# All weight casts issued in the front stage, none in the attention stage

### Which function is being tuned?

```python
# x (8, 4096, 1024); D_FF = 2816; the weights are float32
n = rms_norm(h, attn_norm_g)
q, k, v, xr, gr = split(n @ w_in)
y_attn = diff_attention(q, k, v, lam, rel_bias, subln_g, lambda_init)   # 4 heads, two softmaxes each
y_lru = bidirectional_rglru_group(xr, gr, ...)      # conv, gates, forward and backward scan
h = h + concatenate([y_attn, y_lru]) @ w_out        # w_out  (1024, 1024)
n2 = rms_norm(h, ffn_norm_g)
h = h + (silu(n2 @ w_gate) * (n2 @ w_up)) @ w_down  # w_gate, w_up (1024, 2816), w_down (2816, 1024)
return rms_norm(h, final_norm_g)
```

### Which lines change?

The 46 casts keep their order (out, gate, up, down), but all are begun by GpSimd in the front, after the gating products of unit m: two each after units 2 to 5, one each after units 6 to 21, three each after units 22 to 27, and four after unit 28. The attention begins none, and GpSimd no longer waits there for the key steps that paced them. The 22 casts of w_down now count on two semaphores, one for each half of the FFN columns (12 and 10 pieces), and SyncE waits for a half before its first load of that half.

```diff
--- before.py
+++ after.py
@@ -287,8 +287,10 @@
     for m in range(4 * NB):
         for d in range(2):
             gated(m, d)
-        if 4 <= m < 4 + 2 * FRONT_CASTS and m % 2 == 0:
-            cast(k, pool, (m - 4) // 2)
+        n = m - FRONT_CASTS_FROM
+        if 0 <= n < len(FRONT_CASTS):
+            for piece in range(sum(FRONT_CASTS[:n]), sum(FRONT_CASTS[:n + 1])):
+                cast(k, pool, piece)
 
 
 def pe_front(k, pe):
@@ -611,8 +613,10 @@
 
 CASTS = [("out", r) for r in range(DC)] + [("gate", r) for r in range(DC)] + [("up", r) for r in range(DC)] + \
         [("down", r) for r in range(FC)]
-FRONT_CASTS = 11
-CAST_AT, CAST_EVERY = 26, 4
+
+
+FRONT_CASTS_FROM = 2
+FRONT_CASTS = [2] * 4 + [1] * 16 + [3] * 6 + [4]
 
 
 def cast(k, pool, n):
@@ -620,7 +624,8 @@
     what, r = CASTS[n]
     src, dst = {"out": (k.w_out_d, k.w_out_b), "gate": (k.w_gate_d, k.w_gate_b), "up": (k.w_up_d, k.w_up_b),
                 "down": (k.w_down_d, k.w_down_b)}[what]
-    pool.dma_start(out=dst[r * P:(r + 1) * P, :], in_=src[r * P:(r + 1) * P, :]).then_inc(k.d_cast[what], 16)
+    done = k.d_cast_down[r >= F0[1]] if what == "down" else k.d_cast[what]
+    pool.dma_start(out=dst[r * P:(r + 1) * P, :], in_=src[r * P:(r + 1) * P, :]).then_inc(done, 16)
 
 
 
@@ -750,8 +755,10 @@
             for what in LOADS:
                 n = load(i, *what)
                 yield k.at[k.last[n - WR]] if n >= WR else 60 + 10 * n
-                if i == 0 and what in (("out", 0, 0), ("gate", 0), ("up", 0), ("down", 0, 0, 0)):
-                    sp.wait_ge(k.d_cast[what[0]], 16 * (FC if what[0] == "down" else DC))
+                if i == 0 and what in (("out", 0, 0), ("gate", 0), ("up", 0)):
+                    sp.wait_ge(k.d_cast[what[0]], 16 * DC)
+                if i == 0 and what[0] == "down" and what[2:] == (0, 0):
+                    sp.wait_ge(k.d_cast_down[what[1]], 16 * FH[what[1]])
                 if n >= WR:
                     sp.wait_ge(k.s_ffn, k.last[n - WR] + 1)
                 if what[0] == "out":
@@ -850,13 +857,7 @@
     pool.memset(k.mhalf[:], -0.5).then_inc(k.s_eps, 1)
     n = norms()
     due = next(n)
-    piece = FRONT_CASTS
     for g in range(k.end):
-        if g >= CAST_AT and (g - CAST_AT) % CAST_EVERY == 0 and piece < len(CASTS):
-            if g > LAG:
-                pool.wait_ge(k.s_pv, g - LAG)
-            cast(k, pool, piece)
-            piece += 1
         v = min(g // NT, NU) - 1
         if v >= 0 and g == close_step(v) + 3:
             rstd_heads(v)
@@ -1352,7 +1353,8 @@
             return st.enter_context(nc.psum_tensor("ps_" + name, list(shape), dt))
 
         k.d_prm, k.d_lam, k.d_wbd, k.d_rel, k.d_gv = sem("d_prm"), sem("d_lam"), sem("d_wbd"), sem("d_rel"), sem("d_gv")
-        k.d_cast = {what: sem("d_cast_" + what) for what in ("out", "gate", "up", "down")}
+        k.d_cast = {what: sem("d_cast_" + what) for what in ("out", "gate", "up")}
+        k.d_cast_down = [sem("d_cast_down%d" % i) for i in range(2)]
         k.s_dve0, k.s_act0, k.s_gvm, k.s_gv, k.s_zero = sem("dve_const"), sem("act_const"), sem("gv_mm"), sem("gv"), sem("zeros")
         k.d_win = {what: sem("d_win" + what) for what in COLS}
         k.d_xt = [sem("d_xt%d" % i) for i in range(XT)]
```

### What does the profiler show before the change?

The page is one execution under the profiler, slowest core; times in us unless marked ns, Lnnn a source line. Parts: engine busy times, 40 slices in busy tenths (PEclk is TensorE's granted clock), DMA queues, the critical chain, the costliest instruction groups (busy, mean ns, idle before and its releaser), DMA issues.

```text
span 2601.3 us, 49872 instructions; the slowest of 8 cores (2582.2 to 2601.3 us)
## 1 busy us (share of the span) xinstructions
PE 2353.8 (90%) x17046; PEld 1221.6 (47%) x17046; DVE 1265.5 (49%) x1804; ACT 1625.2 (62%) x1959; POOL 237.3 (9%) x381
## 2 busy tenths in 40 slices
PE   6988984849899999999999999999999999999898
PEld 2433432525455445554555555445545554555443
DVE  4887873314444554455444544444445444534433
ACT  3888877948656665666566656665566666656311
POOL 1212211101100100010001000100010000000100
PEclk9999996979999999999999999999989999999999
DMA  9557744796433343343334333433343244433444
GB/s 176 142 130 146 145 116 148 102 140 147 106 98 101 119 122 90 102 130 111 90 102 128 98 90 102 143 98 90 102 142 82 82 114 130 114 98 99 135 133 135
DMA packets 315001, 304.30 MB, mean 117 GB/s; under 512 B 12804, under 2 KB 277636, under 8 KB 313768
## 3 DMA queue, kind: packets, MB, share of 16 engines
q1 hardware_dynamic: 307592, 275.78, 37.4%
q0 software_dynamic: 7072, 25.17, 7.4%
q10 hardware_dynamic: 96, 0.16, 0.0%
HBM read 275.88 MB, written 69.75 MB: 133 GB/s over the span
## 4 chain that ended last, share of the span: by engine, by line
PE 65%; DVE 5%; ACT 5%; issue 4%; another core or an unknown queue 2%; DMA 1%; POOL 1%; DVEq 0%; SPq 0%; ACTq 0%; POOLq 0%
PE ps_f L975 22%; PE ps_o L899 15%; PE ps_f L988 11%; PE ps_s L884 11%; PE ps_f L951 4%; ACT sb_PT L1072 3%; PE ps_s L975 2%; ACT sb_P L1067 1%; DVE sb_oo L1147 1%; PE ps_s L988 1%; DVE sb_PT L1136 1%; DMA out<-sb_hblk 0%; DVE sb_hblk L1219 0%; PE ps_t L908 0%
## 5 line engine op out<-in xcount | busy, mean ns | idle before, releaser
L1072 ACT ACTIVATE sb_PT<-ps_s,sb_farb 128x1024 bf16<-128x1024 f32 x781 | 873.1, 1118 | 527.6 <-PE ps_s L884 524.2
L899 PE MATMUL ps_o<-sb_Vt,sb_PT 128*128 128x129 bf16 x8192 | 650.0, 223 | 41.6 <-DVE sb_PT L1136 33.8
L975 PE MATMUL ps_f<-sb_mix,sb_wr 128*128 128x512 bf16 x2640 | 662.3, 381 | 14.3 <-DVE sb_actT L1284 11.2
L899 PEld LDWEIGHTS ps_o<-sb_Vt,sb_PT 128*128 128x128 bf16 x8192 | 542.9, 99 | 278.1 <-issue 92.8
L884 PE MATMUL ps_s<-sb_q,sb_kT 64*128 64x512 bf16 x1906 | 377.2, 391 | 70.0 <-ACT sb_PT L1072 32.7
L975 PEld LDWEIGHTS ps_f<-sb_mix,sb_wr 128*128 128x128 bf16 x2640 | 218.4, 97 | 329.9 <-issue 139.5
L988 PE MATMUL ps_f<-sb_wr,sb_actT 128*128 128x512 bf16 x1300 | 326.1, 382 | 0.0
L1136 DVE TENSOR_TENSOR sb_PT<-sb_P,sb_strip 128x1024 bf16<-128x1024 f32 x184 | 224.4, 1224 | 169.6 <-ACT sb_P L1067 160.4
L1278 DVE SCALAR_TENSOR_TENSOR sb_tg<-sb_tg,ps_f 128x512 f32<-128x512 f32 x165 | 113.2, 686 | 386.5 <-ACT sb_tg L1090 386.5
L315 PE MATMUL ps_pj<-sb_nT,sb_w_in 128*128 128x512 bf16 x1024 | 259.5, 395 | 26.0 <-ACT sb_Vt L387 17.3
L1219 DVE TENSOR_TENSOR sb_hblk<-sb_hblk,ps_f 128x512 f32<-128x512 f32 x177 | 121.0, 685 | 310.3 <-PE ps_f L988 222.9
(11 more groups left out here) (118 smaller groups left out, 1780.5 us busy)
## 6 DMA issues: line engine op xcount, KB each, us to landing
sb_wr<-w_gate_b SPq DMA_DIRECT2D x88, 512.0 KB, 4.4
sb_wr<-w_up_b SPq DMA_DIRECT2D x88, 512.0 KB, 5.4
sb_wr<-w_down_b SPq DMA_DIRECT2D x80, 512.0 KB, 3.7
sb_xt<-x SPq DMA_DIRECT2D x32, 512.0 KB, 8.2
sb_wr<-w_out_b SPq DMA_DIRECT2D x32, 512.0 KB, 5.2
sb_hblk<-x SPq DMA_DIRECT2D x32, 512.0 KB, 4.7
out<-sb_hblk SPq DMA_DIRECT2D x32, 512.0 KB, 5.0
sb_A<-a_s SPq DMA_DIRECT2D x32, 256.0 KB, 3.5
```

What stands on the lines that cost most here:

```text
L899: m = pe.matmul(out_region(k, r), lhsT=k.PT[g % NPT][:, w, s * P:(s + 1) * P], rhs=k.Vt[:, kt, h, 0:129], start=(kt == 0 and r % 3 == 0), ...
L975: m = pe.matmul(bank, lhsT=w[:, j, f % 2 * P:(f % 2 + 1) * P], rhs=mix[:, j, :], start=(j == 0), stop=(j == DC - 1))
L1072: act.activation(out=k.PT[g % NPT][:], in_=slot(k, g)[:], func=AF.Exp, bias=k.farb[:, h, side:side + 1]).then_inc(k.s_p, 1)
```

### How fast was the old version?

| what | value |
|---|---|
| time, median | 2600.93 us |
| the profiled execution's own time | 2602.66 us |
| its span, slowest core | 2601.3 us |
| spans of the eight cores | 2582.2 to 2601.3 us |
| busy: TensorE (PE) / ScalarE (ACT) | 2353.8 us (90%) / 1625.2 us (62%) |
| busy: VectorE (DVE) / GpSimd (POOL) | 1265.5 us (49%) / 237.3 us (9%) |
| HBM read / written | 275.88 MB / 69.75 MB |

### Did it help?

Run time went up by 1.3%.

The changed kernel takes 2637.40 us (median) against 2600.63 us: the ratio is 1.0133, 95% interval 1.0109 to 1.0157. It is slower by about 35 us. The profiled execution took 2635.49 us, with a span of 2634.2 us on its slowest core. Some executions ran several per cent longer at a lower granted clock; the ratios in this document leave them out.

What follows compares the result with a forecast made beforehand. It took the attention to run at ScalarE's pace, stalled by casts crowding out a load, and the front's DMA engines to have room. 2601 - 37 (attention) + 17 (front and handover) = 2581 us, range 2555 to 2622.

Steps and rivals of the forecast that it cites:

- 34 us, and 3 us of clock: Attention: without the casts 34 us of ScalarE's shortfall come back, plus 3 us for the clock, granted at 0.73 there.
- The reading of the stall: Attention: casts of gate and up, begun just before, crowd out a g_s load; VectorE waits 51.2 us, ScalarE loses 34.3 us.
- 3 us in each of five crowded blocks: Front: bunched casts make stores, x reloads and first attention loads wait, an estimated 3 us for each of five blocks.
- 2 us at the handover: Passage from front to attention: an estimated 2 us of cost, part of the 17 us set against the gain.
- the casts fit: Front: the moved casts need 116 us of all 16 engines; slices about 0.58 busy, some 160 us free, rise to about 0.88.
- The other side: Front: bunched casts hold x loads and ring stores about 12 us in six blocks, 72 against 37 us; 2636 us, no own chance.

### Why was the prediction wrong: the front's cost was sized at a quarter of what it was?

The main cause of the measured outcome: large casts begun in bunches hold up the front's stores by ten microseconds and more. The front keeps its decays and forward states (h_s) in a ring of three buffers, and ScalarE wants a buffer back about 2 us after the store out of it is begun, so it waits for nearly all of the delay, and TensorE behind it. ScalarE's waits for the store of forward states rose from 9.0 to 73.7 us, and the front's end, the first scores of the attention, moved from 438.4 to 508.9 us. That is more than the 37.6 us won in the attention, hence 2637.4 us instead of 2600.6. What shows the cause: with each cast cut to one row, begun at the same places, the waits were 5.3 us, the front ended at 433.0 us and the kernel took 2560.1 us; with the full casts spread over the block, the large ones one at a time, the waits were 41.1 us, the front ended at 475.9 us and the kernel took 2605.2 us. From run to run the front moves with these waits: 32.6 us less of them and 33.0 us less front when the casts were spread, 21.3 and 22.1 us when the 22 small casts stayed in the attention.

- **That taking the casts out of the attention gives back 34 us, and 3 us of clock: right in sum.** From the first scores to the end it took 2162.9 us before and 2125.3 us after, 37.6 us less, and 2125.8 us without the casts' bytes; the two terms were not measured apart. The reading of the stall held, too: a load of the gate branch (g_s) was late, VectorE waited 51.2 us for it, and the key steps behind it in its order held ScalarE for 34.3 us; in the changed kernel that wait is gone. The stall takes the 13 large casts of gate and up: with only the 22 small ones of down left in the attention, the part after the first scores stayed at 2125.2 us.
- **That the front pays 3 us in each of five crowded blocks and 2 us at the handover, 17 us in all: wrong, and this is the step that failed.** The front paid 70.5 us, and the handover nothing (28.4 us before and after). The term that was mis-sized is the wait in a crowded block: 9.7 to 17.8 us behind each of the five blocks with casts of gate and up, and 1.7 and 5.3 us behind two others. The 3 us rested on ScalarE being busy for 56.6 of 65 us from 260 to 325 us before, "with two large casts per block". That window could not show the price. Of the 11 casts in the front before, only three were large; two of these were begun in the window, at 302.4 and 310.1 us, and the wait that followed them, 3.6 us, began at 330.8 us, after its end. No other block had two. Nor did 3.6 us tell what four would cost. The buffer is wanted 2.6 us after the store's beginning before, and 1.5 to 2.2 us in these blocks after, so there was next to no slack in either. What grew is the time that this one store took to land: 6.1 us behind the two large casts, 11 to 20 us behind the bunches.
- **That the casts fit, because the front's slices would be about 0.88 busy: true, and no help.** The DMA engines' busy share in the windows from 130 to 455 us was 0.75 to 0.87 after the change. But the share is a mean over a block. In one block the engines were over 1.0 busy by the profile for ten microseconds, while ScalarE waited, and 0.01 ten microseconds later. The prediction saw the bunching and gave it too small a price.
- **The other side, 2636 us by x loads and ring stores late by about 12 us in each of six blocks, is what happened, by the ring stores.** Their waits in six blocks were 5.3 to 17.8 us, 12 us in the mean. ScalarE's waits for x were 12.2 us in all after, against 10.7 before, so that half cost next to nothing. That the sum comes within 2 us of the median is in part luck: 9 us of such waits had been there before, and about 6 us came from elsewhere. The prediction gave this path no chance of its own and ended its range at 2622 us, although the trace of before held a warning: a load of g_s begun among the large casts of the attention, at 494.3 us, had taken 82.0 us to land.
- **What else the runs settle.** Moving the bunch to the middle of the block cleared the ring (10.4 us), but then VectorE waited 116.7 us for the store of the gate branch, whose buffer q reuses, and the kernel took 2680.4 us. With buffers of its own for q the same kernel ran at 1.0009 of the time before. So the price of a bunch of casts depends on which reuse of a buffer comes next after it. With the q buffers the DMA engines were 0.97 to 1.02 busy in the windows from 195 to 390 us; that this leaves little more to win is an estimate and was not tried. About 6 of the 70.5 us are not the longer waits for the ring (64.7 us). That they are TensorE's lower granted clock after each stop (0.84 instead of 0.95 from 130 to 195 us) was only argued.
- **What stays open.** With the casts spread the front still ended 43 us later than without their bytes (475.9 against 433.0 us). The remaining ring waits, 39.6 us, nearly account for it, but no run here took the ring's reuse away. Nor is it shown what sets the delay of a store: behind the block with twelve small casts of down, 3072 KB written, the wait was 5.3 us, and behind those with four large ones, 2816 KB, 9.7 to 17.8 us, so it is not the bytes alone.

### What carries over to other kernels?

Before transfers are moved into a stage, don't ask only whether its mean DMA share has room: list the buffers whose reuse waits for a store, and the time between store and reuse, and compare that with the backlog that the moved transfers build when they are begun together. Here the same 46 casts cost 33 us less of the front when they were spread over each block, and a wait that was cleared by moving a bunch came back larger at the next reused buffer. And before a price is read off a window, look whether the wait that it should hold lies in it: the cost of a transfer shows where its backlog meets the next reuse, here 16 to 28 us after four large casts were begun.

### What did the runs show of the hardware?

In these runs a DMA's time to land depended on what was under way with it far more than on its size. In the changed kernel the 128 KB stores of q took 23.9 us in the median, against 4.4 us before; with the casts moved to mid-block they took 2.3 us, and the 256 KB stores of h_s 27.8 us, against 4.3 us before. Both are begun on another queue than the casts, so a separate queue did not keep them apart.

The Trainium skill, page "DMA: Bandwidth & Descriptors", section "Queues, rings and completion order", says that each DMA engine takes turns between its queues, a packet at a time. By that rule, if its packets are those that the profile counts, the long packets of the casts would hold the stores back, and shorter ones would help. With the casts cut into runs of 1 to 1.4 KB this is borne out only in part: the median store of q landed in 8.0 us instead of 23.9, but that of h_s in 10.1 instead of 5.8, and a gate cast in 28.1 instead of 14.0. That run also added 78336 packets under 512 B and shifted when the casts began, so it does not settle the matter.

The casts took more engine time for each MB written than the other transfers for each MB moved. With each cast cut to one row the share of the software queue, on which GpSimd begins the casts, fell from 7.7% to 1.7% of 16 engines' time, and its bytes from 25.17 to 5.92 MB: about 0.060 x 2634 = 158 us for 19.25 MB written, 8.2 us for each MB. The hardware queue moved 275.78 MB in 35.9% of the time, 3.4 us for each MB. Each MB that a cast writes as bf16 is read as 2 MB of float32, which these bytes leave out. With the casts spread over the block the software queue's share was 6.6%, so the same casts took less engine time when fewer of them were under way together.

In the block shown above TensorE stood still for 11.65 us, from 207.2 to 218.9 us. By windows of 2 us its granted clock was 1.00 from 207 to 211 us, 0.85 in the next window, and 0.50, the lower level (1.2 GHz), from 213 to 221 us, so still in the first 2 us after the work came back; it was 0.59 from 221 to 223 us and 1.00 after that.
